# Expert weights through a ring of ten raw units, the gate weights in the same ring, and a gate stage on raw rows

### What does this kernel compute?

```python
def ec_moe(h, w_router, w_gate, w_up, w_down):
    cap = CAPACITY_FACTOR * S // N_EXPERTS          # 128
    aff = jax.nn.softmax((h @ w_router).astype(jnp.float32), axis=-1)
    vals, idx = lax.top_k(aff.transpose(0, 2, 1), cap)
    xg = h[bidx, idx]
    g = jnp.einsum('becd,edf->becf', xg, w_gate)    # d 1024, f 512
    u = jnp.einsum('becd,edf->becf', xg, w_up)
    o = jnp.einsum('becf,efd->becd', jax.nn.silu(g) * u, w_down)
    o = o * vals[..., None].astype(h.dtype)
    return jnp.zeros_like(h).at[bidx, idx].add(o)
...
        h = rms_norm(x, norm_ffn_g[i])
        x = x + ec_moe(h, w_router[i], w_e_gate[i], w_e_up[i], w_e_down[i])
        gate = jax.nn.sigmoid(rms_norm(x, norm_ple_g[i]) @ w_ple_gate[i])
        x = x + gate * (p[i] @ w_ple_proj[i])
    return rms_norm(x, final_norm_g)
```

### What was edited?

All loads of expert weights are written down in one list in the order in which they are split, and go through ten raw slots used in turn; a load waits until the unit ten places before it has been split. The last four entries of the list are the gate weights of the last stage. Fifteen loads are started in the routing stage, where there were twelve, nine of them ahead of the first store of the embeddings. The loops over experts are written out, and the copies of indices and gates into small tiles go. The split of the sixth unit moves from the routing stage to the expert stage. In the expert stage's end, ScalarE and VectorE split the gate weights with the norm's gain, one scalar per row of the weights, multiplied in. The last stage is written anew: it loads all eight row tiles, which stay in SBUF, transposes them as they are, and applies the reciprocal root as the scale of the sigmoid. Its evacuations go by halves, and so does the last tile's finish, with the last half stored from ScalarE.

```diff
+    RING = 10
+    STARTED = RING + 5
...
+    def __init__(self, nc, outer, ctx, w_gate, w_up, w_down, w_next):
...
-        self.raw = sb(nc, ctx, "ex_raw", [P, 6, 4 * FF])
-        self.w_hi, self.w_lo = [sb(nc, ctx, "ex_" + n, [P, 6, 4 * FF], F32R) for n in ("w_hi", "w_lo")]
-        self.raw_in = sems(nc, ctx, *[f"ex_raw_in{u}" for u in range(6)])
+        self.w_next = w_next
+        self.w_hi, self.w_lo = [sb(nc, outer, "ex_" + n, [P, 6, 4 * FF], F32R) for n in ("w_hi", "w_lo")]
+        self.ring = sb(nc, ctx, "ex_raw", [P, self.RING, 4 * FF])
...
 
+        self.order = [(u, 0, u) for u in self.ALL] + [(u, 1, u) for u in self.GATE]
+        for e in range(1, NE):
+            self.order += [(u, e, u) for u in self.UP]
+            if e >= 2:
+                self.order += [(u, e - 1, u) for u in self.DOWN]
+            if e + 1 < NE:
+                self.order += [(u, e + 1, u) for u in self.GATE]
+        self.order += [(u, NE, d) for u, d in zip(self.GATE, self.DOWN)]
+        self.order += [(u, NE, 6 + i) for i, u in enumerate(self.UP)]
+        self.order += [(u, NE - 1, 8 + i) for i, u in enumerate(self.DOWN)]
+        self.index = {(u, turn): m for m, (u, turn, _) in enumerate(self.order)}
+
     def view(self, t, u, chunks):
 
         return t[:, u, :].rearrange("p (k n) -> p k n", k=chunks)
 
-    def load(self, engine, halves, e, first=False, into=None, turn=None):
-
-
-
-        turn = e if turn is None else turn
-        for half, u in zip(halves, into or halves):
-            chunks = 4 if half < 4 else 2
-            rows = slice((half % 2) * chunks * P, (half % 2 + 1) * chunks * P)
-            part = self.weights[half // 2][bass.ds(e, 1), rows, :]
-            if not first:
-                engine.wait_ge(self.lo_ready[u], turn)
-            engine.dma_start(self.view(self.raw, u, chunks), part.rearrange("a (k p) n -> p (a k) n", p=P)).then_inc(self.raw_in[u], 16)
+    def raw(self, u, turn):
+
+        return self.ring[:, self.index[u, turn] % self.RING, :]
+
+    def wait_raw(self, engine, u, turn):
...
+    def load(self, engine, m):
...
+        u, turn, what = self.order[m]
+        if m >= self.RING:
+            before_u, before_turn, _ = self.order[m - self.RING]
+            engine.wait_ge(self.lo_ready[before_u], before_turn + 1)
+        chunks = 4 if what < 4 else 2
+        if what >= 6:
+            part = self.w_next[2 * (what - 6) * P:2 * (what - 5) * P, :]
+        else:
+            e = turn if (u == what) else NE - 1
+            part = self.weights[what // 2][e, (what % 2) * chunks * P:(what % 2 + 1) * chunks * P, :]
+        engine.dma_start(self.view(self.ring, m % self.RING, chunks),
+                         part.rearrange("(k p) n -> p k n", p=P)).then_inc(self.raw_in[m % self.RING], 16)
 
...
-        w_hi, w_lo = [sb(nc, ctx, "re_" + n, [P, PK, D], F32R) for n in ("w_hi", "w_lo")]
+        LAST = slots.ALL[-1]
+        w_raw = slots.view(slots.ring, slots.RING - 1, PK)
+        w_hi, w_lo = slots.view(slots.w_hi, LAST, PK), slots.view(slots.w_lo, LAST, PK)
...
-            sp.dma_start(w_raw[:, :, :], w_ple_proj.rearrange("(k p) d -> p k d", p=P)).then_inc(w_in, 16)
+            sp.dma_start(w_raw, w_ple_proj.rearrange("(k p) d -> p k d", p=P)).then_inc(w_in, 16)
             sp.dma_start(p_rows[:, :, :], p.rearrange("(t p) d -> p t d", p=P)).then_inc(p_in, 16)
-            slots.load(sp, slots.ALL, 0, first=True)
+            for m in range(slots.RING - 1):
+                slots.load(sp, m)
+            sp.wait_ge(w_lo_ready, 1)
+            slots.load(sp, slots.RING - 1)
             for t in range(T):
                 sp.wait_ge(po_ready, 2 * (t + 1))
                 sp.dma_start(ple[t * P:(t + 1) * P, :], po[:, t % 2, :]).then_inc(stored[t % 2], 16)
-                if t >= 2:
-                    slots.load(sp, slots.ALL[t - 2:t - 1], 1)
+                if t < slots.STARTED - slots.RING:
+                    slots.load(sp, slots.RING + t)
             for i in range(2):
                 sp.wait_ge(stored[i], 16 * (T // 2))
...
-            split_slot(dve, slots.ALL[-1])
 
...
-            slots.load(sp, GATE, 2)
-            slots.load(sp, UP, 2)
-            slots.load(sp, GATE, 3)
-            with sp.Fori(2, NE - 2) as e:
-                slots.load(sp, UP, e + 1)
-                slots.load(sp, DOWN, e)
...
                     pool.wait_ge(gathered, e * 16)
-                pool.tensor_copy(take[:, :], tokens[:, bass.ds(e, 1)]).then_inc(take_ready, 1)
-                pool.wait_ge(take_ready, e + 1)
-                if not first:
                     pool.wait_ge(xp_ready, e)
-                pool.sem_inc(started, 1)
-                pool.indirect_dma_start(xg[:, :], None, h_ffn, bass.IndirectOffsetOnAxis(ap=take[:, :], axis=0)).then_inc(gathered, 16)
...
-                pool.tensor_copy(gate_col[:, :], gates[:, bass.ds(e, 1)])
-                pool.tensor_copy(put[:, :], tokens[:, bass.ds(e, 1)]).then_inc(put_ready, 1)
-                pool.wait_ge(put_ready, e + 1)
                 pool.wait_ge(o_ready, e * 2 + 2)
-                pool.sem_inc(started, 1)
-                pool.indirect_dma_start(x_acc, bass.IndirectOffsetOnAxis(ap=put[:, :], axis=0), o[:, :], None,
+                pool.indirect_dma_start(x_acc, bass.IndirectOffsetOnAxis(ap=tokens[:, e:e + 1], axis=0), o[:, :], None,
...
-            gather(0, first=True)
+            gather(0)
             gather(1)
             gather(2)
-            gather(3)
-            scatter(0, first=True)
-            with pool.Fori(3, NE - 1) as e:
-                gather(e + 1)
-                scatter(e - 2)
-            scatter(NE - 3)
-            scatter(NE - 2)
-            scatter(NE - 1)
+            for e in range(NE):
+                if e + 3 < NE:
+                    gather(e + 3)
+                scatter(e)
             pool.wait_ge(scattered, NE * 16)
...
-                    if u in DOWN:
-                        act.wait_ge(down_done, e * 2)
-                    else:
-                        act.wait_ge(gate_done if u in GATE else up_done, e)
-                    act.activation(w_hi[:, u, :], raw[:, u, :], ACT.Copy).then_inc(hi_ready[u], 1)
+                    slots.wait_raw(act, u, e)
+                    if e >= 1:
+                        act.wait_ge(down_done if u in DOWN else gate_done if u in GATE else up_done, e * 2 if u in DOWN else e)
+                    act.activation(w_hi[:, u, :], slots.raw(u, e), ACT.Copy).then_inc(hi_ready[u], 1)
...
             def scale_out(e, first=False):
-                act.wait_ge(put_ready, e + 1)
                 if not first:
                     act.wait_ge(scattered, e * 16)
                 for b in range(2):
                     act.wait_ge(down_done, e * 2 + b + 1)
                     act.activation(o[:, b * 512:(b + 1) * 512], op[:, b * 512:(b + 1) * 512], ACT.Copy,
-                                   scale=gate_col[:, :]).then_inc(o_ready, 1)
-
+                                   scale=gates[:, e:e + 1]).then_inc(o_ready, 1)
+
+            split(DOWN[1:], 0)
             x_columns(0)
             split(GATE, 1)
             silu(0)
...
-            with act.Fori(2, NE - 1) as e:
+            for e in range(2, NE - 1):
                 turn(e)
+            def next_weights(units):
+
+                for u in units:
+                    slots.wait_raw(act, u, splits(u))
+                    if u in DOWN:
+                        act.wait_ge(down_done, splits(u) * 2)
+                    else:
+                        act.wait_ge(up_done, NE)
+                    for c in range(2):
+                        k = 2 * (u - UP[0]) + c
+                        last = act.activation(slot(w_hi, u, 2)[:, c, :], raw_rows(u, c), ACT.Copy,
+                                              scale=ple_gain[:, k:k + 1])
+                    last.then_inc(hi_ready[u], 1)
+
             turn(NE - 1, last=True)
             a_columns(NE - 1)
+            act.wait_ge(ple_gain_in, 16)
+            next_weights(UP)
             scale_out(NE - 1)
+            next_weights(DOWN)
...
+            for u in UP + DOWN:
+                dve.wait_ge(hi_ready[u], splits(u) + 1)
+                for c in range(2):
+                    k = 2 * (u - UP[0]) + c
+                    last = dve.scalar_tensor_tensor(out=slot(w_lo, u, 2)[:, c, :], in0=raw_rows(u, c),
+                                                    scalar=ple_gain[:, k:k + 1], in1=view32(slot(w_hi, u, 2)[:, c, :]),
+                                                    op0=ALU.mult, op1=ALU.subtract)
+                last.then_inc(lo_ready[u], 1)
+
...
+def embed_and_finish(nc, ident, x_acc, ple, slots, final_norm_g, out):
...
+    H = D // 2
+    w_hi, w_lo = [a[:, slots.UP[0]:, :].rearrange("p u (c n) -> p (u c) n", c=2) for a in (slots.w_hi, slots.w_lo)]
...
+        rows = sb(nc, ctx, "ef_rows", [P, T, D])
+        hT_hi, hT_lo = [sb(nc, ctx, "ef_" + n, [P, 2, D], F32R) for n in ("hT_hi", "hT_lo")]
...
```

(235 more changed lines are left out.)

109 lines of the change are left out of this document (48 added, 61 removed).

### Where does the old version spend its time?

One profiled execution on the slowest core, in us unless ns is written; L12 is line 12 of the kernel. 1 busy time (PEld: TensorE's weight loads), 2 busy tenths in 40 slices (PEclk: granted clock), 3 DMA queues, 4 the chain that ended last, 5 costly groups with the idle time before them and its releaser, 6 DMA issues. The chain is left out here.

```text
span 1212.1 us, 16410 instructions
## 1 busy us (share of the span) xinstructions
PE 1044.2 (86%) x5483; PEld 873.9 (72%) x5483; DVE 738.8 (61%) x1148; ACT 709.3 (59%) x1219; POOL 229.2 (19%) x592
## 2 busy tenths in 40 slices
PE   7999997668999999993999855599999999956996
PEld 5888886556878888873878743487787787734884
DVE  6454555346676776754443367268888888735554
ACT  7556555356776777754432244357777777636654
POOL 3633331040202111000000044113122222110000
PEclk9999999678999999996999759799999999987998
DMA  8210000010000000008332278369999999929343
GB/s 285 88 32 27 27 15 9 18 44 1 1 1 19 1 17 1 18 1 292 127 139 105 87 286 315 124 220 396 377 379 396 377 393 380 390 54 346 123 141 120
DMA packets 80254, 186.94 MB, mean 154 GB/s; under 512 B 7182, under 2 KB 17433, under 8 KB 80194
## 3 DMA queue, kind: packets, MB, share of 16 engines
q1 hardware_dynamic: 74128, 169.30, 37.6%
q0 software_dynamic: 4608, 16.78, 5.4%
q10 hardware_dynamic: 1458, 0.11, 0.1%
HBM read 156.79 MB, written 31.47 MB: 155 GB/s over the span
## 5 line engine op out<-in xcount | busy, mean ns | idle before, releaser
L2121 DVE TENSOR_TENSOR ex_w_lo<-ex_raw,ex_w_hi 128x2048 fp32r<-128x2048 f32 x90 | 202.4, 2289 | 53.6 <-ACT ex_w_hi L2069 53.6
L2069 ACT ACTIVATE ex_w_hi<-ex_raw 128x2048 fp32r<-128x2048 f32 x90 | 167.8, 1907 | 12.0 <-PE ex_gp L2006 8.7
L1308 ACT ACTIVATE la_pt_hi<-la_turned 128x512 fp32r<-128x512 f32 x128 | 70.9, 595 | 49.6 <-PE la_turned L1190 48.7
L1444 DVE TENSOR_TENSOR la_pt_lo<-la_turned,la_pt_hi 128x512 fp32r<-128x512 f32 x128 | 82.4, 685 | 27.8 <-ACT la_pt_hi L1308 27.3
L1436 DVE TENSOR_REDUCE la_mx<-la_score 128x1 f32<-128x1024 f32 x64 | 77.6, 1213 | 4.2 <-PE la_score L1181 4.2
L1300 ACT ACTIVATE la_probs<-la_score,la_nm 128x1024 f32<-128x1024 f32 x64 | 71.6, 1119 | 8.1 <-DVE la_nm L1438 8.0
L1190 PE MATMUL la_turned<-ident,la_probs 128*128 128x128 f32 x512 | 70.6, 277 | 5.3 <-DVE la_qk_lo L1431 3.2
L1190 PEld LDWEIGHTS la_turned<-ident,la_probs 128*128 128x128 f32 x512 | 59.3, 144 | 17.4 <-DVE la_qk_lo L1431 6.7
L559 PE MATMUL mx_prod<-mx_w_hi,mx_xT_hi 128*128 128x512 f32 (+2 forms) x192 | 71.3, 371 | 0.0
L561 PE MATMUL mx_prod<-mx_w_hi,mx_xT_lo 128*128 128x512 f32 (+2 forms) x192 | 66.3, 345 | 0.0
L560 PE MATMUL mx_prod<-mx_w_lo,mx_xT_hi 128*128 128x512 f32 (+2 forms) x192 | 66.2, 345 | 0.0
(11 more groups left out here) (321 smaller groups left out, 2926.3 us busy)
## 6 DMA issues: line engine op xcount, KB each, us to landing
ex_raw<-in_w_e_gate_dram SPq DMA_DIRECT2D x32, 1024.0 KB, 12.2
ex_raw<-in_w_e_up_dram SPq DMA_DIRECT2D x32, 1024.0 KB, 12.7
ex_raw<-in_w_e_down_dram SPq DMA_DIRECT2D x32, 1024.0 KB, 11.9
mx_rows<-in_x_dram SPq DMA_DIRECT2D x8, 512.0 KB, 3.6
oq_rows<-y SPq DMA_DIRECT2D x8, 512.0 KB, 5.9
oq_w_raw<-in_w_out_dram SPq DMA_DIRECT2D x16, 256.0 KB, 9.0
op_res<-in_x_dram SPq DMA_DIRECT2D x8, 512.0 KB, 4.3
x_acc<-op_xo SPq DMA_DIRECT2D x8, 512.0 KB, 2.8
```

The source lines that it names most:

```text
L1308: act.activation(pt_hi[:, g % 2, 4 * b:4 * b + 4, j * P:(j + 1) * P], bank(u, b, last)[:, :].rearrange("p (k q) -> p k q", k=4), ACT.Copy) ...
L1444: dve.tensor_tensor(here(pt_lo), bank(u, b, last)[:, :].rearrange("p (k q) -> p k q", k=4), view32(here(pt_hi)), ALU.subtract).then_inc(lo ...
L2069: act.activation(w_hi[:, u, :], raw[:, u, :], ACT.Copy).then_inc(hi_ready[u], 1)
L2121: dve.tensor_tensor(w_lo[:, u, :], raw[:, u, :], view32(w_hi[:, u, :]), ALU.subtract).then_inc(lo_ready[u], 1)
```

### How long did it take before?

| what | us |
|---|---|
| median of the timed runs (1211.74 to 1214.55) | 1212.18 |
| the profiled execution: its own time / its span | 1214.19 / 1212.1 |
| TensorE, VectorE, ScalarE busy in the span | 1044.2, 738.8, 709.3 |
| 800 to 1040 (experts): TensorE busy of 240 | 230.4 |
| 800 to 1040: VectorE, ScalarE busy of 240 | 202.1, 184.3 |
| 880 to 1040: DMA share, GB/s | 1.04 to 1.05, 381 to 387 |
| 704 to 760 (routing): DMA share, GB/s in stretches of 8 us | 0.72 to 1.05, 275 to 421 |
| one split of a 1 MB unit: ScalarE, VectorE, GpSimd | 1.91, 2.29, 4.59 |
| one 128x1024 norm-and-gain on VectorE; one 128x1024 square on ScalarE | 1.28, 1.05 |
| one 128x512 sigmoid on ScalarE, one 128x512 subtraction on VectorE | 0.60, 0.68 |

### What did the forecast say?

TensorE, busy 230.4 of 240 us, was taken to set the pace in the expert stage. The sum was 1212.2 - 7 - 3.5 - 0.3 = 1201.4 us, 1201 with 0.4 us from the ring; range 1194 to 1208.

### What happened to the run time?

Faster: a run takes 0.53% less time than it did.

The changed kernel takes 1206.38 us (median of 7 runs, 1202.63 to 1208.34) against 1212.18 us of the kernel before (1210.13 to 1216.32): a ratio of 0.9947, 95% interval 0.993 to 0.9964. It is faster by about half a per cent. So the comparison of the two profiles starts at the routing stage.

The account below looks back on a forecast made before the run.

Parts of the forecast that it names:

- The seam to the last stage: Last stage's start: with weights ready, first product comes 5.5 to 6 us behind the rows' issue, 7 us earlier.
- The end of the last tile, done by halves: Between last matmul and end of span, 12.2 us with whole-tile steps in sequence: working by halves takes 3.5 us off.
- The routing stage: Loses a 2.28 us split at its end, gives back about 2 us waiting for embedding stores behind nine loads; 0.3 us net.
- The ring of ten raw units: Expert stage: TensorE's waits follow from the order of splits, so the deeper ring gives at most 3 us; 0.4 summed.
- Written-out loops and the dropped index copies: Expert stage: both stand off TensorE's path; no gain entered in the sum.
- The way to end slower: Stores behind prefetch hold up routing 6 us; code and four MB more loads cost TensorE 0.7 us in each of 16 turns.

### Why was the prediction right, and where it was wrong?

The forecast was 1201 us and faster; 1206.4 was measured, within the range of 1194 to 1208, but only 5.8 us of the 11 forecast are there. The main cause of the gain is that the last stage finds its gate weights split and ready, so that its first product comes 6.7 us sooner. The main cause of the shortfall is the routing stage, which became 6.1 us longer because the first stores of the embeddings queue behind ten weight units. That the time still lies in the range is in part luck: the miss of some 6 us there is offset by 2.5 us more than forecast in the expert stage and 1.2 us in stretches that the forecast put at nothing.

- **The seam to the last stage, forecast as 7 us off: right.** From the issue of the rows to the first product the changed kernel takes 5.87 us, the kernel before 12.55: 6.68 us. With the gate weights loaded and split in the last stage, and all else as changed, the kernel took 1211.7 us, no faster than before (ratio 0.9995, 0.9972 to 1.0019): taking that one part away takes the gain away. Of the last stage's 7.4 us up to its last product, 6.2 hang on it; transposing the raw rows gives only 1.2 us without it.
- **The end of the last tile, done by halves, forecast as 3.5 us off: right in kind, a little large.** From the last product to the end of the span it is 9.09 us instead of 12.17, 3.1 us. It was not tried by itself.
- **The routing stage, forecast as 2.3 us gained for a moved split and about 2 us given back, 0.3 us net: wrong, and the largest miss.** It grew by 6.1 us; if the moved split gives its 2.3 us, about 8.4 us were given back, not 2. The mechanism was named (the store of the first embeddings stands behind the prefetched weights, ScalarE waits for it and VectorE's top-k for ScalarE), but this term was sized far too small: one of ScalarE's waits for these stores alone is 12.95 us, and all are 22.1 us, where the kernel before waited 1.5 us. With only six units ahead of the first store the stage took 55.5 instead of 62.4 us and the kernel 1199.9 us; with the order of the loads kept and the stores in ScalarE's own queue, 55.8 us and 1199.2 us. The profile before had what was needed to size it: ten units of 1 MB and the embedding weights and rows ahead of the store are 12 MB, at some 400 GB/s an estimated 30 us from the first load on, where the kernel before issued its first store 18 us behind that. So some 12 us of waiting were to be expected; in the changed kernel the estimate puts the landing at about 732, and it came at 737.3.
- **The ring of ten raw units, forecast as almost nothing, at most 3 us and 0.4 us in the sum: mis-sized.** The stretch from the first to the last expert product shrank by 2.9 us. I had read two waits of ScalarE for raw down weights, 2.6 us in all, as harmless next to TensorE's 13.3 us of waits that come from the order of the splits. Most of these do come from the order: 11.2 us remain. But ScalarE's two waits are late in the stage, and one of them let TensorE stand for 2.12 us, behind which its granted clock was 0.66 over 5 us; the last three turns took 19.34, 19.05 and 21.36 us instead of 18.7. With a ring of six raw units, and so eleven loads instead of fifteen started in the routing stage, all else as changed, the expert stretch is 317.3 us instead of 306.5. So within the new order of loads the ten units are worth 10.9 us, more than the gain over the kernel before shows, which also had six slots and became late only in its last three turns. Why it fared better is open.
- **Written-out loops and the dropped index copies, forecast as off the path: borne out as far as the traces go.** The steady turn of an expert is 18.70 us with and without them. It was not tried by itself.
- **The way to end slower, routing held up by 6 us and TensorE slowed by 0.7 us in each turn by four more MB of loads and written-out code: half of it happened.** The expert stretch took 306.6 us without the four loads and 306.5 with them, so they cost it nothing. The hold-up in routing did come, some 8.4 us against the 6 named.

The sum then reads: -6.7 at the seam, -0.7 in the products, -3.1 at the end, -2.9 in the experts, -0.5 between the stages, +6.1 in routing: -7.8 us by the profiles (the 0.7 and the 0.5 were not forecast, and their causes were not sought), -5.8 by the medians, whose runs spread over some 6 us.

### What carries over to other kernels?

A deeper prefetch is paid for by every small transfer that is issued behind it in the same queue: sum the bytes ahead of it, divide by the rate in that stretch, and put stores that free a buffer ahead of the prefetch or into another engine's queue. Where landing times grow over a stage (10.9 to 14.4 us in the kernel before), loads that are in time at first can be late further on, in its last three turns here and from the sixth turn on with a ring of six units; look at the longest turns and waits one by one, not at the total. And a wait of TensorE that is a little longer than its usual ones can cost as much again in clock: behind one of 2.12 us matmuls started 0.43 us apart instead of 0.23 for 3.4 us, some 1.6 us of work.

### What I had not expected of the hardware

TensorE waited 0.9 us in a turn on average, up to 1.6 us, with the granted clock at 1.00, yet one wait of 2.12 us was followed by 3.4 us at the lower level, and one of 2.99 us, in the changed kernel with only six raw units, by 3.4 us as well. The issue of a transfer can itself be held up: right behind ten loads of 1 MB, the issue of a 512 KB store took 5.43 us; behind only six, with a gap of some 7 us before it, it took 0.34 us. Stores from another engine's queue landed in 6.6 us while 1 MB loads beside them took 18.8 us.
